# Mixture of experts on one core: experts in pairs on column halves, weights as unsplit float32

### Which function is being tuned?

```python
def hierarchical_moe(h, w_rg, b_rg, w_re, b_re, w_g, w_u, w_d):
    # h: (512, 1024); 4 groups of 8 experts; top-1 group, then top-2 experts inside it
    ...
    flat_e = (g_idx[:, None] * EXPERTS_PER_GROUP + top_i).reshape(-1)      # 1024 assignments
    ...
    def run_block(args):
        tok, e, wt = args
        xb = h[tok]
        y = (jax.nn.silu(xb @ w_g[e]) * (xb @ w_u[e])) @ w_d[e]            # 1024 -> 512 -> 1024
        return y.astype(jnp.float32) * wt[:, None]
    ...
```

### What was edited?

Two experts are one block now: 64 rows of each. The rows of the even expert are stationary columns 0 to 63 and write PSUM partitions 0 to 63; those of the odd expert are columns 64 to 127 and write partitions 64 to 127. Weights and activations stay float32; nothing is split. One load brings the same part of two experts, 2 MB, into one of nine buffers, and a buffer is loaded again when TensorE has used it. Four of the nine are loaded from the end of mixer_stage on (they lie in memory that the mixer shares, named spare), eight in all before any is used. Rows past 64 of an expert go to extra blocks of up to 128 rows of one expert; their number is read at run time and is at least 1. The sixteen blocks of pairs are unrolled; the extra blocks are a loop. Storing the token rows moves from SyncE's queue to ScalarE's. The first buffer of second_stage lies elsewhere in work.

```diff
-RAW = 6
-SPLIT = 4
+SLOTS = 9
+EARLY = 4
+BLOCKS = N_EXPERTS // 2
+STEPS = 6 * BLOCKS
+CAP = 64
...
+            def first_experts(n):
+                src = (w["w_exp_gate"], w["w_exp_up"])[n // 2]
+                sp.dma_start(expert_slots(spare, flex, vals, kq)[n].rearrange("p (e n) -> p e n", e=2),
+                             src[0].rearrange("e (p h k) f -> h p e (k f)", p=P, h=2)[n % 2, :, 0:2, :])\
+                  .then_inc(expert_landed[n], 16)
...
             sp.wait_ge(mlo_done, KC)
-            for n, src in enumerate((w["w_exp_gate"], w["w_exp_gate"], w["w_exp_up"], w["w_exp_up"])):
...
+            for n in range(EARLY):
+                first_experts(n)
...
+            for s in range(EARLY, STEPS):
+                if s == SLOTS - 1:
+                    sp.wait_ge(h2_stored, 16 * TC)
+                if s >= SLOTS:
+                    sp.wait_ge(free[s % SLOTS], uses(s))
+                src, h = PARTS[s % 6]
+                e = 2 * (s // 6)
+                sp.dma_start(slots[s % SLOTS].rearrange("p (e n) -> p e n", e=2), src[h, :, e:e + 2, :])\
+                  .then_inc(landed[s % SLOTS], 16)
             sp.wait_ge(experts_done, 1)
...
+            n_late = sp.value_load(last_i[0:1, 0:1], min_val=1, max_val=16)
+            with sp.Fori(0, n_late) as i:
+                e = sp.value_load(exp_i[0:1, bass.ds(i, 1)], min_val=0, max_val=31)
+                for j, (src, h) in enumerate(PARTS):
+                    sp.wait_ge(free[late_slot(j)], i + late_uses(j))
+                    sp.dma_start(slots[late_slot(j)][:, 0:2048].rearrange("p (e n) -> p e n", e=1),
+                                 src[h, :, bass.ds(e, 1), :]).then_inc(landed[late_slot(j)], 16)
...
+            def hidden_half(out, slot_no, h, n_experts):
+
+                parts = slots[slot_no].rearrange("p (e k f) -> p e k f", e=2, k=4)
+                m = P // n_experts
                 for k in range(4):
                     c = 4 * h + k
-                    pe.matmul(out, x_hi[s][:, c, :], lo[:, k, :], start=(h == 0 and k == 0), stop=False)
-                    pe.matmul(out, x_lo[s][:, c, :], hi[:, k, :], start=False, stop=False)
-                    ins = pe.matmul(out, x_hi[s][:, c, :], hi[:, k, :], start=False, stop=(h == 1 and k == 3))
+                    for e in range(n_experts):
+                        ins = pe.matmul(out[m * e:m * e + m, :], x_t[:, c, m * e:m * e + m], parts[:, e, k, :],
+                                        start=(c == 0), stop=(c == KC - 1))
                 return ins
...
+            for b in range(BLOCKS):
+                for j in range(6):
+                    s = 6 * b + j
+                    q = s % SLOTS
+                    if j < 2:
+                        pe.wait_ge(x_done, 2 * b + j + 1)
+                    if j == 4:
+                        if b + 1 < BLOCKS:
+                            transpose_x(b + 1)
+                        transpose_act(b)
+                        if b == 1:
+                            late_list()
+                        pe.wait_ge(a_done, b + 1)
+                        if b:
+                            pe.wait_ge(y_low, b)
+                            pe.wait_ge(y_high, b)
+                    pe.wait_ge(landed[q], 16 * uses(s) + 16)
+                    if j < 4:
+                        hidden_half(bank[2 + j // 2], q, j % 2, 2).then_inc(free[q], 1)
+                    else:
+                        down_half(q, j % 2, 2).then_inc(free[q], 1)
             pe.wait_ge(experts_done, 1)
...
+            n_late = pe.value_load(last_i[0:1, 0:1], min_val=1, max_val=16)
+            with pe.Fori(0, n_late) as i:
+                transpose_x(i + BLOCKS)
...
```

More of the change, by code:

```diff
@@ L1175, in sb, with part @@
             return ctx.enter_context(nc.sbuf_tensor("moe_" + name, shape, dt))
+        taken = [4096]
+        def part(shape):
+            n = shape[1] if len(shape) == 2 else shape[1] * shape[2] if len(shape) == 3 else \
+                shape[1] * shape[2] * shape[3]
+            flat = spare[0:shape[0], taken[0]:taken[0] + n]
+            taken[0] += n
+            if len(shape) == 3:
+                return flat.rearrange("p (a b) -> p a b", a=shape[1])
+            if len(shape) == 4:
+                return flat.rearrange("p (a b c) -> p a b c", a=shape[1], b=shape[2])
+            return flat
         def sem(name):
@@ L1200, in moe_stage @@
-        a_lo = [sb(f"a_lo{i}", [P, 4, 128], F32R) for i in range(2)]
-        logits, r_std = route["logits"], route["r_std"]
[L1203 to L1211, removed]
+        slots = expert_slots(spare, work, vals, kq) + [sb(f"weights{i}", [P, 4096])[:] for i in range(SLOTS - EARLY)]
@@ new lines, in moe_stage @@
+        x_rows, y_rows = work[:, 4096:5120], work[:, 5120:6144]
+        act, silu_g = work[:, 6144:6656], work[:, 6656:7168]
+        x_t = work[:, 7168:8192].rearrange("p (c t) -> p c t", c=KC)
+        a_t = part([P, 4, 128])
+        h2_rows = slots[SLOTS - 1].rearrange("p (t d) -> p t d", t=TC)
+        xs = work[:, 4096:8192].rearrange("p (c t) -> p c t", c=KC)
+        logits, r_std = route["logits"], route["r_std"]
+        shift = part([P, KC])
+        gmax = part([P, TC])
+        g_one = part([P, TC, 4])
@@ L1212, in moe_stage @@
+        g_rank = part([P, TC, 4])
+        g_first = part([P, TC])
+        gexp = part([P, TC, 4])
+        p_group = part([P, TC])
+        e_sel = part([P, TC, 32])
+        emax = part([P, TC, 8])
         eidx = sb("eidx", [P, TC, 8], U32)
[L1213 to L1216, removed]
+        e2 = part([P, TC])
+        den = part([P, TC])
+        flat_e = part([P, TC, 2])
+        chosen = part([P, 32, 8])
@@ L1217, in moe_stage @@
         upto = kq[:, 4096:4352].rearrange("p (e g) -> p e g", g=8)
         ranks = kq[:, 4352:4608].rearrange("p (e g) -> p e g", g=8)
[L1219 to L1222, removed]
+        rank = part([P, 8])
+        more = part([P, 32])
+        more_end = part([P, 32])
+        first = part([P, 32])
         firsts = kq[:, 4608:4864].rearrange("p (e g) -> p e g", g=8)
-        fl = sb("fl", [P, 8])
@@ L1237, in moe_stage @@
-        exp_i = sb("exp_i", [1, NBX], I32)
-        last_f = sb("last_f", [1, 1])
+        odds = kq[:, 4864:5120].rearrange("p (e g) -> p e g", g=8)
+        odd = part([P, 8])
+        over = part([P, 8])
+        place = part([P, 8])
+        pair_one = part([P, 16, 8])
+        fl = part([P, 8])
+        past = part([P, 8])
+        slot = part([P, 8])
+        blk = part([P, 8])
+        slot_one = part([P, 8, 128])
+        blk_val = part([P, 8, 2, 16])
+        late_one = part([P, 8, 16])
@@ L1239, in moe_stage @@
+        late_val = part([P, 8, 2, 16])
+        row_i = sb("row_i", [P, 32], I32)
+        tok_i = sb("tok_i", [P, 33], I32)
+        le = part([1, 16, 32])
+        exp_f = part([1, 16])
+        exp_i = sb("exp_i", [1, 16], I32)
+        last_f = part([1, 1])
         last_i = sb("last_i", [1, 1], I32)
-        iota_row = sb("iota_row", [P, 128])
-        back4 = sb("back4", [P, 4])
+        iota_row = part([P, 128])
+        back4 = part([P, 4])
         not_first = vals[:, 4096:4352].rearrange("p (e g) -> p e g", g=8)
-        tok_code = sb("tok_code", [P, 8])
@@ L1244, in moe_stage @@
[L1244 to L1249, removed]
+        odd_table = vals[:, 4352:4608].rearrange("p (e g) -> p e g", g=8)
+        tok_code = part([P, 8])
+        row_code = part([P, 8])
+        below = part([P, 128])
+        tok_col = sb("tok_col", [P, 1], I32)
@@ L1270, in moe_stage @@
         list_ready = sem("list_ready")
-        rows_ready = sem("rows_ready")
         experts_done = sem("experts_done")
[L1273 to L1279, removed]
+        free = [sem(f"weights_free{i}") for i in range(SLOTS)]
+        gathered = sem("gathered")
         xt_ready = sem("xt_ready")
-        xhi_done = sem("xhi_done")
-        xlo_done = sem("xlo_done")
+        x_done = sem("x_done")
         silu_done = sem("silu_done")
@@ L1285, in moe_stage, with uses, late_slot, late_uses @@
         at_ready = sem("at_ready")
[L1286 to L1304, removed]
+        a_done = sem("a_done")
+        y_low = sem("y_low")
+        y_high = sem("y_high")
+        scattered = sem("scattered")
+        wg = w["w_exp_gate"][0].rearrange("e (p h k) f -> h p e (k f)", p=P, h=2)
+        wu = w["w_exp_up"][0].rearrange("e (p h k) f -> h p e (k f)", p=P, h=2)
+        wd = w["w_exp_down"][0].rearrange("e (p h k) d -> h p e (k d)", p=P, h=2)
+        PARTS = [(wg, 0), (wg, 1), (wu, 0), (wu, 1), (wd, 0), (wd, 1)]
+        def uses(s):
+            return s // SLOTS
+        def late_slot(j):
+            return (STEPS + j) % SLOTS
+        def late_uses(j):
+            return sum(1 for s in range(STEPS) if s % SLOTS == late_slot(j))
+        def done(b, j):
+            if isinstance(b, int):
+                return free[(6 * b + j) % SLOTS], uses(6 * b + j) + 1
+            return free[late_slot(j)], b - BLOCKS + late_uses(j) + 1
```

(213 more changed lines are left out.)

370 lines of the change are left out of this document (73 added, 297 removed).

### What does the profiler show before the change?

The page is one execution under the profiler, slowest core; times in us unless marked ns, Lnnn a source line. Parts: engine busy times, 40 slices in busy tenths (PEclk is TensorE's granted clock), DMA queues, the critical chain, the costliest instruction groups (busy, mean ns, idle before and its releaser), DMA issues. The chain is left out here.

```text
span 1663.1 us, 21177 instructions
## 1 busy us (share of the span) xinstructions
PE 1563.3 (94%) x7648; PEld 1297.5 (78%) x7648; DVE 1212.0 (73%) x1625; ACT 875.9 (53%) x1112; POOL 220.3 (13%) x169
## 2 busy tenths in 40 slices
PE   6999999999879999999999999599997999999995
PEld 5889777887768888888888887477774788888883
DVE  5899876755479999999999998567657634343446
ACT  4521334363468888888888886523333423222322
POOL 0000000000013533433433432000000000000000
PEclk9999999999889999999999999799998999999998
DMA  9333344435279999999999996542101232333201
GB/s 367 116 127 96 101 154 176 160 123 203 79 261 351 365 379 368 373 377 371 377 364 367 375 368 246 206 158 77 51 26 51 88 97 94 101 101 101 83 19 51
DMA packets 121870, 330.50 MB, mean 199 GB/s; under 512 B 12760, under 2 KB 80472, under 8 KB 97104
## 3 DMA queue, kind: packets, MB, share of 16 engines
q1 hardware_dynamic: 110736, 312.63, 51.5%
q0 software_dynamic: 11072, 17.03, 3.0%
HBM read 333.52 MB, written 20.99 MB: 213 GB/s over the span
## 5 line engine op out<-in xcount | busy, mean ns | idle before, releaser
L1758 PE MATMUL moe_bank<-moe_expert_lo,moe_x_hi 128*128 128x512 f32 x512 | 203.3, 397 | 2.5 <-DVE moe_x_lo L1664 2.5
L1760 PE MATMUL moe_bank<-moe_expert_hi,moe_x_hi 128*128 128x512 f32 x512 | 200.4, 391 | 0.0
L1759 PE MATMUL moe_bank<-moe_expert_hi,moe_x_lo 128*128 128x512 f32 x512 | 200.3, 391 | 0.0
L2111 ACT ACTIVATE second_c_hi<-second_c_raw 128x2048 fp32r<-128x2048 f32 x43 | 82.2, 1911 | 159.0 <-PE second_bank L2599 159.0
L1658 DVE TENSOR_TENSOR moe_expert_lo<-kq,moe_expert_hi 128x2048 fp32r<-128x2048 f32 x62 | 141.8, 2287 | 16.3 <-ACT moe_expert_hi L1455 16.2
L2597 PE MATMUL second_bank<-second_cx_lo,second_c_hi 128*128 128x512 f32 x352 | 140.0, 398 | 13.6 <-DVE second_cx_lo L2268 9.9
L1658 DVE TENSOR_TENSOR moe_expert_lo<-vals,moe_expert_hi 128x2048 fp32r<-128x2048 f32 x62 | 141.7, 2288 | 8.5 <-ACT moe_expert_hi L1455 8.4
L2599 PE MATMUL second_bank<-second_cx_hi,second_c_hi 128*128 128x512 f32 x352 | 137.8, 391 | 0.0
L2598 PE MATMUL second_bank<-second_cx_hi,second_c_lo 128*128 128x512 f32 x352 | 137.8, 391 | 0.0
L968 PE MATMUL mixer_bank<-mixer_h_lo,mixer_w_hi 128*128 128x512 f32 x320 | 132.0, 412 | 0.7 <-DVE mixer_w_lo L601 0.5
L2597 PE MATMUL second_bank<-g_lo,second_c_hi 128*128 128x512 f32 x320 | 127.6, 399 | 1.2 <-DVE g_lo L2415 1.2
(11 more groups left out here) (438 smaller groups left out, 3470.3 us busy)
## 6 DMA issues: line engine op xcount, KB each, us to landing
vals<-in_w_exp_up_dram SPq DMA_DIRECT2D x62, 1024.0 KB
kq<-in_w_exp_down_dram SPq DMA_DIRECT2D x62, 1024.0 KB, 7.5
second_c_raw<-in_w_mlp_dram SPq DMA_DIRECT2D x32, 1024.0 KB, 5.1
work<-in_w_exp_gate_dram SPq DMA_DIRECT2D x31, 1024.0 KB
moe_shared<-in_w_exp_gate_dram SPq DMA_DIRECT2D x31, 1024.0 KB
mixer_raw<-in_w_in_dram SPq DMA_DIRECT2D x18, 1024.0 KB, 5.3
mixer_raw<-in_w_mod_t_dram SPq DMA_DIRECT2D x16, 1024.0 KB, 4.9
second_c_raw<-in_w_in_dram SPq DMA_DIRECT2D x7, 1024.0 KB, 10.5
```

The lines of the kernel that those rows point to most:

```text
L1758: pe.matmul(out, x_hi[s][:, c, :], lo[:, k, :], start=(h == 0 and k == 0), stop=False)
L1759: pe.matmul(out, x_lo[s][:, c, :], hi[:, k, :], start=False, stop=False)
L1760: ins = pe.matmul(out, x_hi[s][:, c, :], hi[:, k, :], start=False, stop=(h == 1 and k == 3))
```

### What were the times without the change?

| what | value |
|---|---|
| time, median of 3 | 1666.15 us |
| the profiled execution's span | 1663.1 us |
| TensorE (PE) busy | 1563.3 us, 94% of the span |
| VectorE (DVE) busy | 1212.0 us, 73% |
| ScalarE (ACT) busy | 875.9 us, 53% |
| read from HBM | 333.52 MB |

### What did the forecast say?

Transfers alone were to bound the expert stage at 378 GB/s: loads from 444 us take 510, to 954; 4 and 27 more give 985 us. Against 1039 before, 54 of 1666 are saved: 1612 us, between 1570 and 1665.

### Did it help?

Run time went down by 4.5%.

The kernel after took 1591.07 us (median of 4 runs, 1586.92 to 1593.08), beside 1665.76 us for the kernel before: a ratio of 0.9553, 95% interval 0.9524 to 0.9582. That is 75 us less; the prediction said 54 less, 1612 us.

What follows compares the result with a forecast made beforehand.

Steps and rivals of the forecast that it cites:

- Overlap of column halves: Expert stage: products on two column halves expected to overlap, 48 per pair in 23 us, not 46, as row halves do.
- Everything is full at once: Expert stage before, from 700 us: TensorE busy throughout, VectorE 94 of 100 us, DMA share 0.98 at 378 GB/s.
- 444 us for the start of the loads: Expert stage: loads after the early 8.4 MB start near 444 us, where the stage's first transposes are.
- 4 us for the last half product: End of the expert stage: the last half product adds some 4 us after the loads end at 954 us.
- put to end at 1039 us: Expert stage before: last transposes start at 1033.4 us, then twelve split products at 0.23 us and twelve again.
- Extra block: End of the expert stage: always runs once, about 27 us on TensorE; no expert expected past 64 rows.

### Why the direction was right and the gain larger than forecast

**The main cause.** Before the change TensorE set the pace of the expert stage: 72 split products at about 0.23 us and 12 transposes per expert, 575 us from first to last product for 32 experts, or 18.0 us each. From 500 to 1000 us it waited for nothing. With half the weight bytes left out, that kernel took 1663.66 us, the same time. The change halves the price of an unsplit product by running two experts on the two halves of the array's columns, and that takes TensorE to 23.1 us per pair, 11.6 per expert. The transfers then set the pace, at 426 GB/s, some 30.8 us per pair (943.3 less 574.0 us for twelve pairs), 15.4 per expert in place of 18.0. With both experts on the whole array, everything else kept, the kernel took 1829.11 us: without the overlap the change would have cost 163 us. With half the bytes left out after the change, it took 1500.52 us: there the transfers are the limit.

**Overlap of column halves: right.** The forecast took it over from attention products that overlap on halves of the rows, and expected it of halves of the columns. Eight paired products take 3.43 us, eight on the whole array one after another 6.86 us, a factor of 2.0. "TensorEngine Tiling (Array Packing)" of the Trainium skill says under Key Properties that tiles work independently, with weight loads and matmuls of different ones in parallel; the trace agrees, with that factor. The gain doesn't hang on which product stands next to which: with all products of one expert of a unit ahead of the other's, the kernel took 1592.53 us, and the odd half of one unit ran beside the even half of the next. TensorE took 25.4 us for a pair then, not 23.1, still less than the transfers' 30.8.

**"Everything is full at once": the wrong step.** The prediction read a DMA share of 0.98 at 378 GB/s as a full queue, and took 378 GB/s as the pace of the transfers afterwards. It was TensorE's pace, seen on the queue: before the change the queue waited for a free buffer 400.4 us of the 500 from 500 us. The term was mis-sized: the 192.9 MB that are loaded within the stage were put at 510 us, and at the 426 GB/s that were measured they take 453. The number was in view: early in the kernel before, four loads of 1 MB issued together moved 430 GB/s in ten microseconds. The share itself can't be read as headroom. From 700 to 800 us it stood at 0.98 with 378 GB/s before the change, at 0.62 with 199 when half of those bytes were left out, at 1.01 with 426 after the change and at 0.81 with 307 when both experts used the whole array, so that a full share would be 386, 321, 422 and 379 GB/s. "DMA: Bandwidth & Descriptors" of the Trainium skill gives 435 GB/s as the ceiling of the paths into the on-chip memory, under Where 436 GB/s comes from, and says that for loads from HBM about 358 binds, half of a stack's 716 for each of two cores. Here one core ran alone, and all its transfers, mostly loads from HBM, came to 426: the first figure is the nearer one.

**Why 57 us less of loading gave 21 us.** The prediction added up 444 us for the start of the loads, their time, 4 us for the last half product and 27 us for the extra block. With 453 us of loading this sum ends the stage at 928 us; with 510 it said 985, and the stage ended at 969. Two things were left out of it, worth some 36 of the 41 us between 928 and 969. First, the transfers ran dry until the first product had freed a buffer: from 444 to 500 us about 19 MB moved where 426 GB/s would have moved 24, some 11 us. Nine loads were issued before that product (not eight, as the section on the change has it), the ninth at 467.5 us, and the tenth only at 484.0. The first product came at 478.4 us, where it was 468.5 before the change, since the gather of its rows waited 21.0 us for the store of the token rows, which landed beside weight loads already under way (12.6 us in the median, 2.7 before the change). Second, some 10 MB of token and result rows share the DMA engines with the weights, 25 us at that rate by estimate. The last 5 us stay open. So the sum had two errors of opposite sign, and that it came out 21 us off and not further is in part luck. Another 4 us come from the kernel before, whose stage was put to end at 1039 us and ended at 1043.2.

**Extra block: right.** One was expected and one ran, from 943.3 to 968.8 us: 25.5 us against the 27 put down for it. It had no rows to compute (its result rows moved no bytes that the trace shows): this price is paid for a loop that runs at least once.

**What stays open.** The kernel before, with one product of three and a quarter of the splitting, took 1607.91 us and moved 392 GB/s, not 426. So some 17 us of the gain may belong to what else the change brought, and not to TensorE alone. Loads of 1 MB in the new ring still moved 426 GB/s (1588.32 us), so it is not their size. Bytes in flight, the number of gathers and scatters, and the lower clock of that light run (0.72) were not separated. Nor was the larger early load: 8.4 MB come before the stage in place of 4.2, by estimate 10 us of transfers at 426 GB/s.

### What carries over to other kernels?

A transfer queue that shows a share near 1 may only be following another engine: look who waits for whom, and for the highest GB/s of the same loads anywhere in the trace, before taking a rate as the ceiling. Where an operand has at most 64 rows, two float32 products on the two column halves cost the time of one: 0.43 us for each, less than three split products on the whole array at about 0.23 us, and the splitting is taken off two other engines. When one engine stops setting the pace, add everything that shares the next one (rows gathered, stored and scattered, the time until the first buffer is free) to its sum.

### What did the runs show of the hardware?

- Two float32 products of 128 rows, 64 columns and 512 elements, on different halves of the columns, run in the time of one: 3.43 us for eight in place of 6.86.
- TensorE runs products of a later unit on one half while the other half still works off an earlier unit: with the halves' products in blocks of four, the first record of the next unit starts at 506.13 us, and records of the unit ahead of it in the program still start at 506.55 and 506.98 us.
- The transfers of one core ran at 426 GB/s from 574 to 925 us, 143 of 149.6 MB of them weight loads from HBM, with loads of 2 MB; with loads of 1 MB they ran at 426 GB/s from 600 to 900 us.
- The stores of token rows (512 KB each) took 12.6 us to land in the median beside weight loads on another queue, and 2.7 us without them before the change; the stage's first product came about 10 us later.
